# Memory squares added by GpSimd, row sums from one source, own-score decay in one fp32r pass, two page groups scored in the key stage

## The edit

1. POOL adds the squares of the memory in three steps (the upper half of the tiles to the lower: 4, 2, 1), and PE sums one tile for each block of tokens, 2 matmuls instead of 16.
2. In `residual` DVE adds the last tile's square to `rb` as well; `sum_squares` for r = 1 and 2 has one source (2 matmuls instead of 4; r = 0 stays). The sums for each token have one source (5 matmuls instead of 10), and the own tokens' squares are added over the 8 tiles by DVE into `xss`, which PE sums with 1 matmul instead of 8. The counts of `sq_added` are listed in `ADDED`.
3. The negative decay becomes two fp32r parts, rounded in rows 0 to 11 and remainder in rows 32 to 43 of `ncR`, the rest zero (POOL clears it). ACT copies the selection rows twice into `selR`. One fp32r matmul with 44 rows takes the place of the fp32 matmul.
4. Group 2 of the past is scored in the key stage, at z = 4, ahead of the last product, and group 3 right behind the loop; POOL gathers group 2's values ahead of the copy of `lfx`.
5. The late weight ring uses the semaphores of `raw` for the slots of `raw`, not twelve of its own. The order of SP's loads stays as it is.

```
@@ DVE @@
+                    if j == KD - 1:
+                        dve.wait_ge(sq_done, KD * (r + 1))
+                        dve.wait_ge(sq_added, added + j)
+                        nc.vector.tensor_tensor(rb[:], rb[:], sq[:, j % 2], ALU.add).then_inc(sq_added, 1)
...
-            dve.wait_ge(sq_done, 3 * KD)
+            dve.wait_ge(ev("xsq_done"), 1)
+            nc.vector.tensor_reduce(xss[:], xsq[:].rearrange("p k n -> p n k"), AX_X, ALU.add).then_inc(ev("xsq_done"), 1)
...
-            nc.vector.tensor_scalar(ncT[:], ps[0:NH, 6, :], -1.0, None, ALU.mult)
+            dve.wait_ge(ev("lfs_done"), 1)
+            link(nc.vector.tensor_scalar(ncR[0:NH], ps[0:NH, 6, :], -1.0, None, ALU.mult))
+            nc.vector.scalar_tensor_tensor(out=ncR[NC_LO:NC_LO + NH], in0=ps[0:NH, 6, :], scalar=-1.0, in1=ncR[0:NH].bitcast(F32),
+                                           op0=ALU.mult, op1=ALU.subtract)
@@ ACT @@
             nc.scalar.activation(aoH[:], xg[:], ACT.Copy).then_inc(ev("aoH_done"), 1)
+            act.wait_ge(ev("cst_in"), 16)
+            for at_ in (0, NC_LO):
+                nc.scalar.activation(selR[at_:at_ + NC_LO], cst[0:NC_LO, K_SEL:K_SEL + HP * P], ACT.Copy)
             act.wait_ge(ev("rsT_ready"), 1)
@@ PE @@
-                for n, src in enumerate((rb[:], sq[:, (KD - 1) % 2])):
+                sources = (rb[:],) if r else (rb[:], sq[:, (KD - 1) % 2])
+                for n, src in enumerate(sources):
...
-                    for k in range(KD):
-                        mm = nc.tensor.matmul(ps[:, 4, t:t + 1], msq[:, k, t * P:(t + 1) * P], ones[:, 0:1], start=(k == 0), stop=(k == KD - 1))
+                    mm = nc.tensor.matmul(ps[:, 4, t:t + 1], msq[:, 0, t * P:(t + 1) * P], ones[:, 0:1], start=True, stop=True)
...
+                nc.tensor.matmul(ps[0:rows, 1, t:t + 1], rb[:, t0:t0 + rows], ones[:, 0:1], start=True, stop=True, skip_group_check=True)
+            pe.wait_ge(ev("xsq_done"), 2)
+            mm = nc.tensor.matmul(ps[0:TQ, 1, 8:9], xss[:], ones[:, 0:1], start=True, stop=True, skip_group_check=True)
...
+                    pe.wait_ge(*step("queries", "spread"))
+                    past_scores(SCORE_ORDER[0])
+            pe.wait_ge(ev("cq_done"), 1)
+            past_scores(SCORE_ORDER[1])
...
-                    nc.tensor.matmul(ps[:, u % 2, :], cst[0:NH, K_SEL + u * P:K_SEL + (u + 1) * P], ncT[:], start=True, stop=False, skip_group_check=True)
+                    nc.tensor.matmul(ps[:, u % 2, :], selR[0:NC_LO + NH, u * P:(u + 1) * P], ncR[0:NC_LO + NH], start=True, stop=False, skip_group_check=True)
@@ POOL @@
+            for n, half in enumerate((4, 2, 1)):
+                pool.wait_ge(step("memory_norm", "squares")[0], n + 1)
+                nc.gpsimd.tensor_tensor(msq[:, 0:half], msq[:, 0:half], msq[:, half:2 * half],
+                                        ALU.add).then_inc(step("memory_norm", "squares")[0], 1)
...
             key_pages(0, 5)
+            pool.wait_ge(xo_done, KD)
+            nc.gpsimd.memset(ncR[:].bitcast(F32), 0.0)
...
+            value_pages(0)
             pool.wait_ge(w_used, C_K + HP)
             pool.wait_ge(ev("cq_done"), 1)
...
-            for n_scored, G in enumerate(SCORE_ORDER):
+            for n_scored in range(1, 4):
+                value_pages(n_scored)
```

86 lines of the change are left out of this document (45 added, 41 removed).

## The program it belongs to

```
def rmsnorm(x, g):                      # g * x / sqrt(mean(x^2) + eps)
def memory_kv(mem, g_norm, w_kv, g_k):
    kv = rmsnorm(mem, g_norm) @ w_kv
    k = rmsnorm(kv[..., :MEM_W] per head, g_k);  v = kv[..., MEM_W:]
layer 0:  z = rmsnorm(x, norm1) @ conv_w_in
          mix = silu(layernorm(depthwise conv, width 31, of glu(z)))
layer 1:  q, k = rmsnorm per head;  v;  logf = log_sigmoid(z_f + b_f)
          c = cumsum(logf)
          score(q, k) = q.k / 8 + c[q] - c[k], causal, softmax over past and own keys
both:     x = x + concat(mix, memory attention) @ w_o
          x = x + swiglu(rmsnorm(x, norm2))
```

## Baseline

| | |
|---|---|
| median of 3 runs | 935.29 us (931.13 to 996.85) |
| profiled execution, its own time | 929.6 us |
| its span (slowest core, 6) | 927.8 us |
| spans of the cores | 907.4 to 927.8 us |
| busy: PE, PEld, DVE, ACT, POOL | 883.2, 757.4, 546.6, 365.4, 87.6 us |
| chain that ended last | PE 82%, DVE 8%, ACT 5%, issue 3%, DMA 2% |
| DMA | 130.74 MB, mean 141 GB/s |

### Its profile

How to read it: one execution, slowest core, us unless ns; L and a number is a source line. 1 busy time by engine, 2 the same in 40 slices (tenths; PEclk the granted TensorE clock), 3 DMA queues, 4 the chain that set the end, 5 groups by cost and what they waited for, 6 DMA issues and landing times.

```text
span 927.8 us, 15786 instructions; the slowest of 8 cores (907.4 to 927.8 us)
## 1 busy us (share of the span) xinstructions
PE 883.2 (95%) x6783; PEld 757.4 (82%) x6783; DVE 546.6 (59%) x713; ACT 365.4 (39%) x540; POOL 87.6 (9%) x94
## 2 busy tenths in 40 slices
PE   4999999989999999999999999999989988889998
PEld 4987777579999999999999999999958844445554
DVE  6779776677554444444444353444337875479987
ACT  6533332365432222222222222223244222388775
POOL 0300002200000000000000000001332061000000
PEclk9989999999999999999999999999998996999999
DMA  9524433523322223332232323224478266379993
GB/s 270 166 85 134 142 98 98 101 72 114 115 69 92 92 92 92 94 93 94 91 91 82 104 80 109 80 88 158 153 218 283 69 206 226 115 260 316 339 329 127
DMA packets 38733, 130.74 MB, mean 141 GB/s; under 512 B 6736, under 2 KB 6928, under 8 KB 38408
## 3 DMA queue, kind: packets, MB, share of 16 engines
q1 hardware_dynamic: 34120, 110.01, 37.8%
q0 software_dynamic: 4400, 18.47, 6.6%
q10 hardware_dynamic: 144, 1.25, 0.4%
HBM read 118.45 MB, written 4.75 MB: 133 GB/s over the span
## 4 chain that ended last, share of the span: by engine, by line
PE 82%; DVE 8%; ACT 5%; issue 3%; DMA 2%; another core or an unknown queue 1%; SPq 0%; DVEq 0%; ACTq 0%
PE ps L1393 51%; PE ps L1405 6%; PE ps L1665 5%; PE ps L1607 4%; PE ps L1481 3%; ACT wH L988 2%; DVE wL L430 2%; PE ps L1417 2%; PE ps L1463 1%; DMA raw<-w_k 1%; DMA raw<-w_conv 1%; PE ps L1820 1%; PE ps L1517 1%; PE ps L1774 1%
## 5 line engine op out<-in xcount | busy, mean ns | idle before, releaser
L430 DVE TENSOR_TENSOR wL<-raw,wH 128x1024 fp32r<-128x1024 f32 (+1 forms) x147 | 177.0, 1206 | 171.5 <-ACT wH L988 166.0
L988 ACT ACTIVATE wH<-raw 128x1024 fp32r<-128x1024 f32 (+1 forms) x147 | 151.2, 1032 | 182.2 <-PE ps L1393 138.9
L1393 PE MATMUL ps<-aH,wH 128*128 128x260 f32 x992 | 203.0, 286 | 2.5 <-DVE wL L430 1.6
L1393 PE MATMUL ps<-aH,wL 128*128 128x260 f32 x992 | 200.5, 284 | 0.0
L1393 PE MATMUL ps<-aL,wH 128*128 128x260 f32 x992 | 200.2, 283 | 0.0
L1393 PEld LDWEIGHTS ps<-aH,wH 128*128 128x128 f32 x992 | 154.2, 190 | 6.5 <-issue 4.1
L1393 PEld LDWEIGHTS ps<-aH,wL 128*128 128x128 f32 x992 | 153.6, 189 | 0.0
L1393 PEld LDWEIGHTS ps<-aL,wH 128*128 128x128 f32 x992 | 153.5, 189 | 0.0
L1393 PE MATMUL ps<-gH,wH 128*128 128x260 f32 x352 | 71.0, 283 | 0.0
L1393 PE MATMUL ps<-gH,wL 128*128 128x260 f32 x352 | 70.8, 282 | 0.0
L1393 PE MATMUL ps<-gL,wH 128*128 128x260 f32 x352 | 70.7, 282 | 0.0
(11 more groups left out here) (362 smaller groups left out, 1313.4 us busy)
## 6 DMA issues: line engine op xcount, KB each, us to landing
raw<-w_gu SPq DMA_DIRECT2D x57, 512.0 KB, 4.6
raw_late<-w_gu SPq DMA_DIRECT2D x31, 512.0 KB, 6.8
raw<-w_dn SPq DMA_DIRECT2D x23, 512.0 KB, 8.4
raw<-w_out SPq DMA_DIRECT2D x15, 512.0 KB, 4.7
raw_late<-w_dn SPq DMA_DIRECT2D x15, 512.0 KB, 8.8
raw<-w_conv SPq DMA_DIRECT2D x14, 512.0 KB, 3.9
shifted<-u_all SPq DMA_DIRECT2D x88, 72.4 KB, 2.0
raw<-w_mem SPq DMA_DIRECT2D x8, 512.0 KB, 10.7
```

What stands on the lines that cost most here:

```text
L430: nc.vector.tensor_tensor(wL[s][:, 0:size], loaded_at(c)[0], wH[s][:, 0:size].bitcast(F32), ALU.subtract).then_inc(lo_done, 1)
L988: nc.scalar.activation(wH[s][:, 0:size], source, ACT.Copy).then_inc(hi_done, 1)
L1393: mm = nc.tensor.matmul(ps[:, 2 * slot + h, 0:HT], weights[s][:, w], a[:, k0 + k, h * HT:(h + 1) * HT], start=(first and k == 0 and n == 0 ...
```

## Measured

Faster: a run takes 1.4% less time than it did.

Over four runs each, the changed kernel takes 920.84 us in the median (919.25 to 937.42), the kernel before 938.11 (931.13 to 996.85). The ratio is 0.986, with a 95% interval of 0.9811 to 0.991: some 1.4% or 13 us faster. The interval leaves out no change, and the gain is under 2%. On a second chip the same kernel took 922.85 us against 935.14, ratio 0.9876 (0.9835 to 0.9917), or 11.6 us. Forecast were 918 us and a gain of 14.7. (The medians are over all executions; the ratios leave out the slow ones, in which the cores of a die show a lower granted clock for a long stretch.)

The account below looks back on a forecast made before the run. TensorE, with 82% of the chain, was taken to bound the kernel. Terms 4.7 + 0.9 + 3.0 + 1.5 + 1.5 + 3.1 = 14.7 us turn 929.6 into 914.9, about 918 us in the runs; range 906 to 929.

Parts of the forecast that it names:

- main case: Whole kernel: 11 to 18 us gained, 915 to 922 us in the runs; chance 0.58.
- Memory sums, 4.7: Squared memory sums near 50 us: fewer one-column matmuls and no clock fall gain 4.7 us, bounds 3.5 to 5.9.
- The adds on POOL, 3.8 us, diagonal at 33.6: After the memory squares: three POOL adds take 3.8 us, and the first diagonal runs from 29.8 to 33.6.
- 0, bounds +1.5 and -1.7: DVE's split at 30.02 us: waits for the adds instead of the diagonal, changing the sum by 0, bounds +1.5 and -1.7.
- a split under the adds of more than 2.9 us: Sign of being wrong: a DVE split during POOL's memory adds takes longer than 2.9 us.
- Row sums, 0.9 at 254 and 3.0 at 642: Sums at 254 and 642 us: one source and fewer one-column passes gain 0.9 and 3.0 us.
- The clock behind the one-column sums, 1.5, bound 0: Value chunks behind the sums at 642 us: 1.5 us more if the clock fall goes, 0 on a core without it.
- Key stage, 1.5: 700 to 760 us: one-pass decay in units 0 and 1 gains 1.5 us, bounds 0 and 1.6.
- Attention, 3.1: 760 to 810 us: cheaper decay gains 1.5 us in unit 3, 1.6 in units 4 and 5; together 3.1, bounds 1.6 and 4.6.
- The hole goes: Rival: core 6's 10.1 us of low clock in the attention disappears, about 909 us in the runs; chance 0.20.
- Less arrives: Rival: other engines or remaining clock falls cut the gain to 9.0 or 7 us, 924 to 927 in the runs; chance 0.17.
- Slower: Rival: low clock spreads to the products from 700 to 745 us, all 35 us of it giving 950; chance 0.05.

Follow-up runs that it names:

- e1: The kernel before with only the memory squares added by POOL and summed by PE in 2 matmuls; 942.32 us beside 944.33, no ratio.
- e2: The kernel before with only the row sums, token sums and own-token sums from one source; 937.81 us, ratio 0.9984.
- g3: The changed kernel as it is, measured again on the second chip; 922.85 us, ratio 0.9876 against the kernel before.
- e3: The kernel before with only the decay of own scores as one fp32r pass; 944.3 us, ratio 1.0065.
- e4: The kernel before with only groups 2 and 3 scored in the key stage and group 2's values gathered earlier; 946.87 us beside 944.33, no ratio.
- h1: The kernel before with both the one-pass fp32r decay and groups 2 and 3 scored in the key stage; 929.16 us, ratio 0.9953.
- f1: The changed kernel with the decay of own scores left out in units 2 to 5, a bound and no result; profiled run of 922.14 us.
- f3: The changed kernel with key pages 5 to 12 gathered two for each value weight chunk; 918.27 us, ratio 0.9843 against the kernel before.
- g1: The changed kernel with the sample's own scores ahead of the 16 matmuls of the past's decay; 923.0 us, ratio 0.9863 against the kernel before.

## Review

### Why the prediction was right or wrong

The time (918 forecast, 920.84 and 922.85 measured) came out near the main case, but its terms did not all hold; errors of both signs partly cancelled.

**Memory sums, 4.7.** Core 6, whose rows were taken, gained 5.2 us, and DVE becomes the chain as forecast; the fall of clock at that place, on seven of eight cores before, is gone on all eight here and on the six cores of e1 at full clock, and stays on six in e2. The size was off for the others. Core 6 and two others, with the longer fall, took 75.7 us before and four with a shorter one 74.1, and its were made to stand for eight cores: 3.7 us is what a core with the shorter fall gains, and core 2, which had none, shows that the matmuls alone were worth 2.7 (73.1 to 70.4). What the term left out is the second diagonal: on three cores here and on seven in g3 it holds up DVE, and part or all of the gain goes.

**The adds on POOL, 3.8 us, diagonal at 33.6.** Missed in size: 5.4 to 6.7 us, and the diagonal starts at 35.4 to 36.4. The adds were priced in proportion to POOL's product, without a wait for DVE. At their shortest on the eight cores they take 2.38, 1.29 and 0.73 us, or 4.4, and the rest is waiting; on core 6 the next three rows of POOL's timeline show them in the change:

```profile
24.57 3.71 POOL L2038 TENSOR_TENSOR msq<-memT 128x2048 f32<-128x2048 f32 x1 [6.55 <-DMA memT<-mem_T]
28.36 5.45 POOL L2041 TENSOR_TENSOR msq<-msq 128x1024 f32<-128x1024 f32 x3
...
35.95 2.00 POOL L2029 TENSOR_TENSOR diag<-cst 128x1024 f32<-128x1024 f32 x1
```

That miss cost nothing at the sums themselves, as the cover of 18 us was far larger. The answer "0, bounds +1.5 and -1.7" for DVE's split was right for the wrong reason. On core 6 that split still takes 2.31 us under the adds (2.88 before). On four of the eight cores it is the split near 36.5 that meets the diagonal now, with 2.62 us instead of 1.21, and the one near 30 is shorter (1.28 to 1.96). So the collision was moved by one split on these; and in the mean the first memory sum starts hardly later than without the adds (51.1 us, and 50.0 to 50.9 in the five kernels without them). On core 7 a split comes earlier, and one of the prediction's signs of being wrong, a split under the adds of more than 2.9 us, is there:

```profile
27.51 3.37 DVE L440 TENSOR_TENSOR wL<-raw,wH 128x1024 fp32r<-128x1024 f32 x1
```

It ends with the second of the adds under way, 2.2 us over its normal time; that this is why the sums of core 7 start 1.6 us after those of core 6 is not shown. All this agrees with the exclusive lock of the Trainium skill, "SBUF — State Buffer", section "SBUF: two separate sides", by which the one that comes second waits for the whole instruction of the first.

**Row sums, 0.9 at 254 and 3.0 at 642.** 0.84 and 2.86, and shown by e2. DVE's extra additions, the copies of ACT and the constants delay nothing.

**The clock behind the one-column sums, 1.5, bound 0.** 1.3 on the three cores that had the fall, nothing on the five that had none. The bound named them; the sum took the value of core 6.

**Key stage, 1.5.** 1.25, by e3, less 0.15 for the order, by e4. A decay pass costs 0.42 us and not 0.25. The price came from the memory chunk's twelve matmuls, which also have 512 columns, but stand in an unbroken row of their kind; the decay pass stands alone between the fp32 matmuls of q.k. Why it takes longer there no kernel tests. Both units together still save 1.25 of the 1.6 that 0.8 each would give. And "covered by the reciprocal waits there" fails on two of eight cores: DVE's second operation for the two parts takes 0.68 us, and PE waits for what stands behind it, on core 6:

```profile
724.34 0.49 PE L1766 MATMUL ps<-lfs,vec 128*1 128x192 f32 x2 [0.53 <-DVE work L795]
```

That is the 36.9 us of two cores in the table. The wait is there on three cores of e3 and five of h1, and on none of the kernels without part 3.

**Attention, 3.1.** This is the step that failed on half of the cores: "Units 4 and 5 go through PE without a wait" does not hold on cores 0 to 3, where the first values of the past come 16.8 us after the decay whatever the decay costs, down to none at all (f1); only 0.6 us is won behind them. On cores 4 to 7, at half clock, PE does set the pace, and the piece behind the maximum falls by 2.2 us, with e3 as the witness. It is the clock and not the die: core 2 of the kernel before, with a granted clock of 0.51 from 757 to 767 us, took 16.1 us for that piece, as cores 4 to 7 did. Unit 3 at half clock takes 0.72 us for its pass where 0.5 was set. The other 1.2 us on cores 4 to 7 come from the piece ahead of the maximum, which none of e3 (longer by 2.9), e4 (shorter by 1.2) and h1 (as before) settles. Together 3.4 and 0.6 on cores 4 to 7, and 0.6 on cores 0 to 3: 3.1 lies near the 4.0 of the former by luck as much as by the reading, since part of it came by another road.

**The rivals.** *The hole goes*: it does not. 20 to 24 us on cores 4 to 7, against 16.8 on the others, with a granted clock of 0.66 from 754 to 768 us. It cost 9.4 us over the 16.9 of the other cores, and 3.4 of these are gone. *Less arrives*: for the slowest core of the profiled execution (8.2 us) this is what happened, with the collision and the falls of clock on core 7; over the runs it is not. *Slower*: from the first head sum of the keys to the decay of the past the clock stays at 1.00 on all eight cores, group 2's thin matmuls notwithstanding; the 0.15 is their price.

**What the sum left out.** The wait for key weights behind the values, 18 us from the last value to the first key product, was ahead of the key stage's terms and untouched by the change. f3 took 2.4 us of it, nearly as much as the row sums at 642 gave.

### What to carry to other kernels

Price a removed matmul from the clock level of the typical core, not from the one core whose page is open, and price a new one from a row in which it stands as it will stand: a pass of 512 columns took 0.25 us in a row of its kind and 0.42 alone. One-column matmuls cost twice at the first place, once for themselves and once for the fall of clock behind them (e1); where another engine has room ahead of them, added rows are the cheaper sum. But a stage that runs earlier meets the other engines at another moment: look for the pair of DVE and POOL instructions that begin within a few tenths of a us of each other, as the second diagonal and the square did, since the change can turn their order. And where two engines arrive at a point together, as DVE and PE at the sample's maximum on cores 0 to 3, taking work from one of them alone gives nothing, which one kernel that leaves the work out shows at once.

### What the hardware did that was not expected

From the decay of the past to the sample's maximum, cores 0 to 3 take 4.0 to 4.6 us in every profile, and cores 4 to 7 take 5.1 to 13.6. In the changed kernel DVE of core 6 idles 4.93 us there, for a signal, and ACT, which waits for another result of PE (transposed at 749.3 to 750.0 by its records), goes on in the same moment:

```profile
754.18 2.29 DVE L834 TENSOR_REDUCE stat<-ps 96x1 f32<-96x2048 f32 x1 [4.93 <-remote]
754.25 0.60 ACT L1308 ACTIVATE pT<-ps 128x512 f32<-128x512 f32 x1 [4.97 <-remote]
```

while on core 0 DVE goes on without a wait:

```profile
749.41 2.27 DVE L834 TENSOR_REDUCE stat<-ps 96x1 f32<-96x2048 f32 x1
```

The same instructions stand ahead of it on both. That DVE and ACT are let go together points to PE's side. PE of core 6 is busy for 1.40 of the 4 us from 750 to 754 (core 0: 2.97), and the clock of core 6 then falls to its lower level (0.90 in 750 to 754 us, 0.66 in 754 to 768). g1 excludes the order of the burst as the reason; the DMA share from 750 to 754 us is 0.75 or more on all eight cores. Why one die is late and the other not was not found.

A POOL add loses to DVE as well as DVE to POOL. The three adds on core 0 of e1, as a group by line (shortest, median and longest in ns):

```profile
L2020 POOL TENSOR_TENSOR msq<-msq x3: 735/2301/2396, 27.7 to 32.5; 128x1024 f32<-128x1024 f32 x1, 128x512 f32<-128x512 f32 x1, 128x256 f32<-128x256 f32 x1
```

The 1024 elements take 2.40 us and the 512 take 2.30, hardly less, while the split at 30.08 runs beside the latter, which begin at 30.16, in its normal 1.23. Six us on it is the split (35.88) that takes 2.62, beside a diagonal (35.40) that keeps its normal 2.00. In both, as at the second diagonal above, the one that begins first keeps its time and the other is held.
